# Joining the delta rule's triangular inverses on quarters of TensorE

**Profile.** The page is one execution under the profiler, slowest core; times in us unless marked ns, Lnnn a source line. Parts: engine busy times, 40 slices in busy tenths (PEclk is TensorE's granted clock), DMA queues, the critical chain, the costliest instruction groups (busy, mean ns, idle before and its releaser), DMA issues. The chain is left out here.

```text
span 2385.3 us, 29510 instructions
## 1 busy us (share of the span) xinstructions
PE 2208.3 (93%) x10461; PEld 1752.4 (73%) x10461; DVE 1744.5 (73%) x1764; ACT 1383.1 (58%) x1481; POOL 503.2 (21%) x328
## 2 busy tenths in 40 slices
PE   8999955889989999999997899989999999999985
PEld 5677754877868888888884586658778888888872
DVE  3359858455479988988984684463689889899866
ACT  3135435234238788788783516753267887878852
POOL 0000040001113333333330001102123333333422
PEclk9999986899989999999998899999899999999997
DMA  4011010115049999999993231051089999999955
GB/s 152 18 45 45 27 29 21 20 41 209 36 164 378 376 384 389 390 392 392 386 354 152 78 106 55 27 214 45 29 304 391 384 387 391 382 398 388 388 189 233
DMA packets 133803, 524.03 MB, mean 220 GB/s; under 512 B 38208, under 2 KB 42720, under 8 KB 99168
## 3 DMA queue, kind: packets, MB, share of 16 engines
q1 hardware_dynamic: 114720, 489.42, 54.1%
q0 software_dynamic: 19008, 33.60, 3.7%
HBM read 505.39 MB, written 51.92 MB: 234 GB/s over the span
## 5 line engine op out<-in xcount | busy, mean ns | idle before, releaser
L2123 DVE TENSOR_TENSOR w_lo_e<-raw,w_hi_e 128x2048 fp32r<-128x2048 f32 x192 | 439.2, 2292 | 54.4 <-ACT w_hi_e L2072 49.4
L2072 ACT ACTIVATE w_hi_e<-raw 128x2048 fp32r<-128x2048 f32 x192 | 367.7, 1918 | 128.6 <-PE ps L1352 101.3
L1350 PE MATMUL ps<-w_hi_e,x_hi_e 128*128 128x512 f32 x1024 | 408.7, 399 | 6.0 <-DVE w_lo_e L2123 6.0
L1352 PE MATMUL ps<-w_hi_e,x_lo_e 128*128 128x512 f32 x1024 | 402.1, 393 | 0.0
L1351 PE MATMUL ps<-w_lo_e,x_hi_e 128*128 128x512 f32 x1024 | 401.8, 392 | 0.0
L2123 DVE TENSOR_TENSOR w_lo_e<-raw_more_e,w_hi_e 128x2048 fp32r<-128x2048 f32 x128 | 292.8, 2288 | 65.6 <-ACT w_hi_e L2072 64.7
L2072 ACT ACTIVATE w_hi_e<-raw_more_e 128x2048 fp32r<-128x2048 f32 x128 | 245.6, 1919 | 13.8 <-PE ps L1352 13.8
L1983 POOL DMA_INDIRECT expert_rows<-hT,idx_e x64 | 97.1, 1517 | 688.0 <-ACT hT L2086 688.0
L1350 PEld LDWEIGHTS ps<-w_hi_e,x_hi_e 128*128 128x128 f32 x1024 | 194.4, 190 | 45.3 <-issue 6.8
L1352 PEld LDWEIGHTS ps<-w_hi_e,x_lo_e 128*128 128x128 f32 x1024 | 194.2, 190 | 41.9
L1351 PEld LDWEIGHTS ps<-w_lo_e,x_hi_e 128*128 128x128 f32 x1024 | 194.5, 190 | 38.7
(11 more groups left out here) (411 smaller groups left out, 4308.1 us busy)
## 6 DMA issues: line engine op xcount, KB each, us to landing
raw<-in_moe_w_up SPq DMA_DIRECT2D x126, 1024.0 KB, 7.7
raw_more_e<-in_moe_w_down SPq DMA_DIRECT2D x64, 1024.0 KB, 7.4
raw_more_e<-in_moe_w_gate SPq DMA_DIRECT2D x62, 1024.0 KB, 7.0
hT<-in_moe_w_gate SPq DMA_DIRECT2D x62, 1024.0 KB
raw<-in_moe_w_down SPq DMA_DIRECT2D x62, 1024.0 KB, 8.6
y_c<-expert_rows SPq DMA_DIRECT2D x32, 512.0 KB, 10.4
h_rows<-h SPq DMA_DIRECT2D x24, 512.0 KB, 2.6
w_ch<-in_w_ch SPq DMA_DIRECT2D x17, 512.0 KB, 3.6
```

The source lines that it names most:

```text
L1350: pe.matmul(out, lhs[0], rhs[0], start=start, stop=False)
L1352: return pe.matmul(out, lhs[1], rhs[0], start=False, stop=stop)
L2072: act.activation(w_hi[:, p.split, :], ring[p.raw], ACT.Copy).then_inc(taken, 1)
L2123: v.tensor_tensor(w_lo[:, p.split, :], ring[p.raw], w_hi[:, p.split, :].bitcast(F32), ALU.subtract).then_inc(split, 1)
```

**Starting point.**

| what | value |
|---|---|
| median of 3 runs | 2382.07 us |
| lowest and highest | 2374.56 and 2387.17 us |
| the profiled execution, its span | 2387.06 us, 2385.3 us |
| mean granted TensorE clock | 0.958 |
| TensorE busy (matmuls) | 2208.3 us, 93% |
| VectorE busy | 1744.5 us, 73% |
| ScalarE busy | 1383.1 us, 58% |
| GpSimd busy | 503.2 us, 21% |

**Reference program.**

```python
lower = jnp.where(strict, jnp.einsum('bnhid,bnhjd->bnhij', k_beta, k) * decay, 0.0)
t_inv = lax.linalg.triangular_solve(eye + lower, jnp.broadcast_to(eye, lower.shape),
                                    left_side=True, lower=True, unit_diagonal=True)
u = jnp.einsum('bnhij,bnhjd->bnhid', t_inv, v * beta[..., None])
w = jnp.einsum('bnhij,bnhjd->bnhid', t_inv, k_beta * jnp.exp(g)[..., None])
...
def step(state, xs):
    qg_i, kg_i, u_i, w_i, attn_i, gl_i = xs
    v_new = u_i - jnp.einsum('bhcd,bhde->bhce', w_i, state)
    o = jnp.einsum('bhcd,bhde->bhce', qg_i, state) + jnp.einsum('bhij,bhje->bhie', attn_i, v_new)
    state = state * gl_i[..., None, None] + jnp.einsum('bhcd,bhce->bhde', kg_i, v_new)
    return state, o
```

**Modification.** Both 64-row blocks of a tile are kept on their own half of the 128 partitions, with 64 columns in place of 128, and the products of the joins are 64x64 on quarters of the array (rows and columns 0 to 63 or 64 to 127). T5, X5 and X6 become half as wide. The second join reads its keys straight from bkq, so the buffer C6 and its load are gone; what it adds to TT5 is a block that was zero, written by a scaling with -1 instead of a subtraction. A tile's joins are 56 instructions by the program, 16, 24, 8 and 8, in place of 40 (8, 16, 8 and 8). The lower left block of TT5 is set to zero once. The core of the diff:

```diff
@@ hybrid
-        joins = Joins(m, nc.alloc_sbuf_tensor_at("joins", [P, 4, 2, B_HEADS, P], F32, offset=place), bkq, t_dram, s_inv)
+        joins = Joins(m, nc.alloc_sbuf_tensor_at("joins", [P, 3, 2, B_HEADS, P // 2], F32, offset=place), bkq, t_dram, s_inv)
@@ class Joins
-            at = slice(SUB * b, SUB * (b + 1))
+            rows, cols = slice(SUB * b, SUB * (b + 1)), slice(SUB * (b % 2), SUB * (b % 2 + 1))
             for k, x in enumerate((self.T, self.TT)):
-                sp.dma_start(x[at, j, :, at], self.t_dram[k, t, :, b].rearrange("h i c -> i h c")).then_inc(self.s_t[j], 16)
+                sp.dma_start(x[rows, j, :, cols], self.t_dram[k, t, :, b].rearrange("h i c -> i h c")).then_inc(self.s_t[j], 16)
...
-    def load_far(self, sp, t):
-        j = t % 2
-        sp.dma_start(self.C6[0:P // 2, j, :, P // 2:], self.bkq[0:P // 2, 0, :, t * P + P // 2:(t + 1) * P]
-                     ).then_inc(self.s_c6[j], 16)
@@ delta_net
-        T5, TT5, X5, X6 = tile("T5"), tile("TT5"), tile("X5"), tile("X6")
+        T5, X5, X6 = (sb(x, [P, 2, H, C], scope=scope) for x in ("T5", "X5", "X6"))
+        TT5 = tile("TT5")
+        BLOCKS_64 = [slice(0, C), slice(C, P)]
+        UPPER, LOWER = BLOCKS_64
+        part = lambda b, rows, hd: ps[rows, b, hd * C:(hd + 1) * C]
+        parts = lambda b, rows: ps[rows, b, 0:H * C].rearrange("p (h w) -> p h w", w=C)
@@ sync
                     joins.load_blocks(sp, t)
                     joins.load_near(sp, t)
-                    sp.wait_ge(x6_mm, t - 1)
-                    joins.load_far(sp, t)
@@ tensor
                     for hd in range(H):
-                        mm = pe.matmul(head(XB(t), hd), C5[:, j, hd], T[:, j, hd], start=True, stop=True)
+                        for rows in BLOCKS_64:
+                            mm = pe.matmul(part(XB(t), rows, hd), C5[rows, j, hd], T[rows, j, hd], start=True, stop=True)
...
-                        pe.matmul(head(XB(t), hd), TT[:, j, hd], X5[:, j, hd], start=True, stop=True)
-                        mm = pe.matmul(head(TB(t), hd), X5[:, j, hd], TT[:, j, hd], start=True, stop=True)
+                        pe.matmul(part(XB(t), UPPER, hd), TT[UPPER, j, hd], X5[UPPER, j, hd], start=True, stop=True)
+                        pe.matmul(part(TB(t), LOWER, hd), X5[LOWER, j, hd], TT[LOWER, j, hd], start=True, stop=True)
+                        mm = pe.matmul(part(TB(t), UPPER, hd), X5[UPPER, j, hd], TT[UPPER, j, hd], start=True, stop=True)
...
-                    pe.wait_ge(s_c6[j], 16 * (t // 2 + 1))
                     for hd in range(H):
-                        mm = pe.matmul(head(XB(t), hd), C6[:, j, hd], T5[:, j, hd], start=True, stop=True)
+                        mm = pe.matmul(part(XB(t), LOWER, hd), bkq[UPPER, 0, hd, t * P + C:(t + 1) * P], T5[UPPER, j, hd],
+                                       start=True, stop=True)
...
-                        mm = pe.matmul(head(TB(t), hd), X6[:, j, hd], TT5[:, j, hd], start=True, stop=True)
+                        mm = pe.matmul(part(TB(t), UPPER, hd), X6[LOWER, j, hd], TT5[LOWER, j, hd, C:], start=True, stop=True)
@@ vector
+                for j in range(2):
+                    v.memset(TT5[LOWER, j, :, 0:C], 0.0)
...
-                    v.tensor_tensor(dst[:, t % 2], bank(bank_of(t)), col(beta[:, t]), ALU.mult).then_inc(done, 1)
+                    by_row = beta[rows, t, :, None].to_broadcast([rows.stop - rows.start, H, C])
+                    v.tensor_tensor(dst[rows, t % 2], parts(XB(t), rows), by_row, ALU.mult).then_inc(done, 1)
...
-                    v.tensor_tensor(T5[:, j], T[:, j], bank(XB(t)), ALU.subtract)
-                    v.tensor_tensor(TT5[:, j], TT[:, j], bank(TB(t)), ALU.subtract).then_inc(t5_out, 1)
+                    v.tensor_tensor(T5[UPPER, j], T[UPPER, j], parts(XB(t), UPPER), ALU.subtract)
+                    for rows in BLOCKS_64:
+                        ins = v.tensor_tensor(TT5[rows, j, :, rows], TT[rows, j], parts(TB(t), rows), ALU.subtract)
+                    ins.then_inc(t5_out, 1)
...
-                    v.tensor_tensor(TT5[:, j], TT5[:, j], bank(TB(t)), ALU.subtract).then_inc(t6_out, 1)
+                    v.tensor_scalar(TT5[UPPER, t % 2, :, C:], parts(TB(t), UPPER), -1.0, None, ALU.mult).then_inc(t6_out, 1)
```

More of the change, by code:

```diff
@@ L213, in hybrid @@
         s_sys, s_inv = sem("systems_out"), sem("inverses_out")
-        place = (nc.sbuf_usable_end - 16 * B_HEADS * P * 2) // 64 * 64
-        joins = Joins(m, nc.alloc_sbuf_tensor_at("joins", [P, 4, 2, B_HEADS, P], F32, offset=place), bkq, t_dram, s_inv)
+        place = (nc.sbuf_usable_end - 3 * 4 * B_HEADS * P) // 64 * 64
+        joins = Joins(m, nc.alloc_sbuf_tensor_at("joins", [P, 3, 2, B_HEADS, P // 2], F32, offset=place), bkq, t_dram, s_inv)
         inner = ExitStack()
@@ L527, in _ @@
                 inverse.load(sp)
-                sp.wait_ge(joins.zero, 4)
+                sp.wait_ge(joins.zero, 3)
                 for t in range(2):
-                    joins.load_keys(sp, t)
+                    joins.load_near(sp, t)
                 inverse.store(sp)
@@ L538, in _ @@
                 pool.memset(v_back[0:C, 0, :], 0.0).then_inc(before, 1)
-                for x in (joins.T, joins.TT, joins.C5, joins.C6):
+                for x in (joins.T, joins.TT, joins.C5):
                     pool.memset(x, 0.0).then_inc(joins.zero, 1)
@@ L868, in __init__ @@
     def __init__(self, m, space, bkq, t_dram, s_inv):
-        self.T, self.TT, self.C5, self.C6 = (space[:, n] for n in range(4))
+        self.T, self.TT, self.C5 = (space[:, n] for n in range(3))
         self.bkq, self.t_dram, self.s_inv = bkq, t_dram, s_inv
         self.zero = m.sem("dn_zero")
-        self.s_t, self.s_c5, self.s_c6 = ([m.sem(f"dn_{x}_in{j}") for j in range(2)] for x in ("t", "c5", "c6"))
+        self.s_t, self.s_c5 = ([m.sem(f"dn_{x}_in{j}") for j in range(2)] for x in ("t", "c5"))
     def load_blocks(self, sp, t):
@@ L884, in load_near @@
             rows = slice(SUB * b, SUB * (b + 1))
-            to = slice(SUB * (b + 1), SUB * (b + 2))
-            sp.dma_start(self.C5[rows, j, :, to], self.bkq[rows, 0, :, t * P + SUB * (b + 1):t * P + SUB * (b + 2)]
+            sp.dma_start(self.C5[rows, j, :, SUB:], self.bkq[rows, 0, :, t * P + SUB * (b + 1):t * P + SUB * (b + 2)]
                          ).then_inc(self.s_c5[j], 16)
-    def load_far(self, sp, t):
-        j = t % 2
-        sp.dma_start(self.C6[0:P // 2, j, :, P // 2:], self.bkq[0:P // 2, 0, :, t * P + P // 2:(t + 1) * P]
-                     ).then_inc(self.s_c6[j], 16)
-    def load_keys(self, sp, t):
-        self.load_near(sp, t)
-        self.load_far(sp, t)
 def delta_net(m, z, bkq, vb, kbg, kg, attnT, beta, glast, joins):
@@ L909, in tile @@
             return sb(name, [P, k, H, P], scope=scope)
-        T, TT, C5, C6 = joins.T, joins.TT, joins.C5, joins.C6
-        T5, TT5, X5, X6 = tile("T5"), tile("TT5"), tile("X5"), tile("X6")
+        C = P // 2
+        T, TT, C5 = joins.T, joins.TT, joins.C5
+        T5, X5, X6 = (sb(x, [P, 2, H, C], scope=scope) for x in ("T5", "X5", "X6"))
[4 more added lines that the diff above has]
+        parts = lambda b, rows: ps[rows, b, 0:H * C].rearrange("p (h w) -> p h w", w=C)
         u, wT, v_new, o, state = tile("u"), tile("wT"), tile("v_new"), tile("o"), tile("state")
@@ L923, in delta_net @@
         KV, OB, YB = 4, (lambda t: 5 + t % 2), 7
-        zeroed, s_t, s_c5, s_c6 = sem("dn_zeroed"), joins.s_t, joins.s_c5, joins.s_c6
+        zeroed, s_t, s_c5 = sem("dn_zeroed"), joins.s_t, joins.s_c5
         x5_mm, x5_out, t5_mm, t5_out = (sem(f"dn_{x}") for x in ("x5_mm", "x5_out", "t5_mm", "t5_out"))
@@ L1044, in _, with scale @@
                 v.memset(eps[:], NORM_EPS).then_inc(zeroed, 1)
+                for j in range(2):
+                    v.memset(TT5[LOWER, j, :, 0:C], 0.0)
                 v.memset(state[:, 0], 0.0).then_inc(s_out, 1)
-                def scale(t, mm, bank_of, dst, done):
+                def scale(t, mm, rows, dst, done):
                     v.wait_ge(mm, t + 1)
-                    v.tensor_tensor(dst[:, t % 2], bank(bank_of(t)), col(beta[:, t]), ALU.mult).then_inc(done, 1)
+                    by_row = beta[rows, t, :, None].to_broadcast([rows.stop - rows.start, H, C])
+                    v.tensor_tensor(dst[rows, t % 2], parts(XB(t), rows), by_row, ALU.mult).then_inc(done, 1)
                 def join_first(t):
@@ L1088, in _ @@
                     for t in join:
-                        scale(t, x5_mm, XB, X5, x5_out)
+                        scale(t, x5_mm, slice(0, P), X5, x5_out)
                     for t in use[:1]:
@@ L1096, in _ @@
                     for t in join:
-                        scale(t, x6_mm, XB, X6, x6_out)
+                        scale(t, x6_mm, LOWER, X6, x6_out)
                     for t in use[1:]:
```

**Outcome.** New time over old: 0.9925, so faster.

The changed kernel takes 2365.66 us (median of 7 runs, 2358.66 to 2370.12) against 2381.21 us for the kernel before (median of 7 runs, 2374.56 to 2387.17). The ratio is 0.9925, with a 95% interval of 0.9913 to 0.9938, so it is faster by about 18 us, between 15 and 21 us.

A forecast was written before the change was run, and what follows sets the result against it. TensorE was taken to bound the delta-rule stage's steady part; a 22 us pair becomes 18.5 to 19 us, four times about 3.2 us saves 13 us, nothing behind changes: 2370 us, range 2360 to 2381 us.

The forecast's parts named there:

- The price of the small products: Delta-rule joins, per pair: 112 smaller instructions take 6.3 us, or 4.5 us if quarters overlap, instead of 8.9 us.
- The chain of loads as a floor of 17 to 18 us a pair: Delta-rule stage: fetching the next pair's blocks, with closing products and subtractions, keeps a pair at 17 to 18 us or more.
- Shorter handovers on VectorE: Delta-rule joins: VectorE's 0.691 us scalings shrink to half their columns, shortening handovers between small products; no separate saving given.
- Four times 3.2 us: Delta-rule stage: four pairs carry joins and each saves about 3.2 us, 13 us in all.
- The first two pairs: Delta-rule stage: the first pair has no load wait before it; the second gains a little from the earlier load.
- The way to the other side: Delta-rule pairs: idle TensorE loses clock, unchanged products take up to 4 us over the saving, near 2390 us; slower: 0.04.

**Why the prediction was right.**

The prediction said 2370 us with a range of 2360 to 2381 us; the kernel took 2365.66 us. The main cause is the one that the prediction gave. The delta-rule stage is bound by TensorE, and the joins' products on quarters of the array fill 5.2 us of a pair of tiles instead of 8.9 us; the steady pair went from 22.0 to 19.1 us. With the products of the first join issued twice and all else kept, the steady pair took 21.9 us again and the whole kernel 2378.04 us, 0.9993 of the time of the kernel before as it was timed beside it (interval 0.9975 to 1.0011).

Point by point:

- **The price of the small products.** (x5, t5, x6 and t6 are the products that make X5, T5, X6 and T6.) The prediction bounded the joins of a pair between 6.3 us (half a slot each) and 4.5 us (a start every 0.04 us, if neighbours on different quarters overlap), hence a saving of 2.7 to 4.4 us. They fill 5.2 us, so the joins alone save 3.7 us. x6 and t6, which stay on one quarter, need 0.067 us an instruction from group to group, against 0.112 us for the whole products. x5 alternates between two quarters and needs 0.034 us: its 32 instructions fill 1.08 us, as long as the 16 of x6 (1.07 us), so the work on the second quarter costs no time. t5 has 32 of its 48 instructions on one quarter and fills 2.00 us, less than twice x6. The prediction's 0.04 us doesn't follow from the row it names, three instructions of the attention scores: the three starts there lie 0.05 us apart, at the lower clock level (granted 0.50).
- **What the bound left out.** The pair saved 2.9 us, not 3.7 us. The other 0.8 us went into the changes between quarters and the whole array, eight in a pair, about 0.1 us each: the unchanged `read_state`, with a change on either side, fills 1.09 instead of 0.89 us, twice a pair; the first state product 1.00 instead of 0.89 us, twice; the ways into x5 and x6 are 0.1 us longer each. The Trainium skill's page "TensorEngine Tiling (Array Packing)", section Key Properties, says that changing the tiling mode drains the engine, and that different tiles can execute in parallel; the trace agrees with both, by these gaps and by x5's 0.034 against x6's 0.067 us an instruction.
- **The chain of loads as a floor of 17 to 18 us a pair.** The prediction held that this chain keeps a part of the saving from the end. This step failed: the loop of loads is shorter than that, and it binds in the second pair alone. By SyncE's queue in the kernel after, the loads of the second and the third pair begin 15.6 us apart, where TensorE waited for a load in between (start, duration, engine, line):

```profile
430.62 3.63 SPq L880 DMA_DIRECT2D joins<-inverses  x8
446.18 3.63 SPq L880 DMA_DIRECT2D joins<-inverses  x8
```

The steady pair, 19.1 us with TensorE busy for 17.8 us of it, lies 3.5 us above that, and no product waits for a load there. With the dropped load put back, the steady pair stayed at 19.1 us and the stage grew by 0.6 us. What kept the 3.7 us from arriving in full was the changes above.

- **Shorter handovers on VectorE.** They carry nothing in a steady pair: with the scalings and the last operation of the second join at their old width VectorE was busy 1.33 us longer and the pair stayed at 19.1 us.
- **Four times 3.2 us.** The sum of 13 us was near the 14.1 us of the stage, its shares were not. The first pair gave 1.9 us and the second 6.1 us. A steady pair gave 2.9 us and not 3.2 us; what made up for it is the clock in the second pair, which the sum did not hold, so that part is luck.
- **The first two pairs.** They have to be read together, because in both kernels the second pair's first join waits for a load, and the loads start only when the first pair's first join has left its buffers. From the start of the stage to the product that waits it took 20.1 us before and takes 16.4 us after. Of these 3.7 us, 2.3 us are the shorter first join, behind which the loads begin (7.2 us into the stage before, 4.9 us after), and 1.4 us the chain of loads itself (12.9 against 11.5 us), about half of it the dropped load; the other half was not followed. From that product to the next pair's x5 it was 22.8 us and is 18.6 us. Of these 4.2 us, about 2.6 us are what a steady pair gives from that point on (21.2 against 18.6 us). The other 1.6 us are clock: before, after a wait of 3.48 us, TensorE ran at the lower of its two levels for 3.4 us (granted 0.50 from 449.5 to 452.9 us); after, behind a wait of 1.97 us, it stayed at full clock. That the shorter wait kept the clock up was not tested by itself.
- **The way to the other side.** A weak form of what the prediction named did happen, in the first pair. TensorE stood idle there between the joins' products, not for loads but for VectorE's operations between x6 and t6 (0.91 and 0.18 us). Its clock rose 5.0 us into the stage (4.4 us before) and fell again behind these waits, and the unchanged products of `uw` began at the lower level (granted 0.50 from 434.2 to 437.5 us). All five traces with quarter products show this fall in the first pair, the one before doesn't; that the waits cause it was not tested. The two lines are from TensorE's timeline of the kernel after (start and duration in us, engine, line):

```profile
437.14 0.58 PE L983 MATMUL ps<-vb,TT 128*128 128x128 f32 x2
437.56 0.39 PE L982 MATMUL ps<-TT,h 128*128 128x128 f32 x2
```

It makes the first pair longer but costs next to nothing, because TensorE waits for a load right behind it, and that comes no later. In the execution with GpSimd's memsets as long as before, whose delta-rule code is the same, the first pair took 14.5 us and not 13.7 us; the wait was 1.06 us and not 1.97 us, and the product came 16.2 us into the stage.

- **What it missed.** The prediction looked at nothing ahead of the stage. There the smaller join buffers shorten GpSimd's memsets from 3.62 to 1.45 us. GpSimd's run of multiplications then ends earlier, and a small VectorE operation that stands until that run ends takes 6.75 instead of 8.91 us. With the memsets as long as before the operation took 8.90 us again. The delta-rule stage began 2.3 us earlier in the profiled execution after than in the one before. In that single execution the start did not move back by that much, because the rest of the attention stage was 1.5 us shorter there, 0.9 us of it in score products that ran at TensorE's higher clock level.

The stage (14.1 us) and its earlier start (2.3 us) make 16.4 us, inside the 15 to 21 us that the timed runs give. The further 12 us between the two profiled spans lie in unchanged stages, and no run ties them to the change.

**What to carry to other kernels.**

Where a stage runs TensorE back to back, products padded with zeros to 128x128 cost their full slot. As 64x64 products each group of them filled 56 to 60% of its former time here, with one quarter at work or with two side by side, so what counts is the number of products on the busiest quarter. Count the changes between quarters and the whole array as well (about 0.1 us each here), so fewer and longer groups of small products should pay; that was not tried. When a buffer shrinks, follow its memset: on GpSimd it can decide when an operation on VectorE gets to run.

**What the runs showed of the hardware.**

- From group to group, a 64x64 float32 instruction with 64 columns takes 0.067 us on one quarter and 0.034 us when two quarters alternate, both into the same PSUM bank on different partitions; within the group of x5 one starts every 0.029 us. A 128x128 one with 128 columns starts every 0.112 us.
- A VectorE operation on 128x8 elements in SBUF, 0.17 us otherwise, stood for 6.75 to 8.9 us and ended 0.02 to 0.04 us after a run of eight GpSimd multiplications in all three traces shown here. The Trainium skill's page "SBUF — State Buffer", section "SBUF: two separate sides", says that VectorE and GpSimd share a pair of ports as an exclusive lock; of a VectorE operation with two inputs in SBUF, as this one, and a GpSimd operation that reads SBUF, the first holds it for its whole instruction while the other blocks. The trace agrees that VectorE stands, and shows it standing through the whole run of GpSimd instructions, not one.
- A VectorE operation on 64 partitions takes as long as on 128 with the same columns: 0.427 and 0.424 us.
